# A two-layer trunk kernel: 24 score tiles of the dense expert stage computed before its loop, and a new split of the work in the gate stage

### Which function is being tuned?

```python
def one(xt):
    q = (xt @ wq).reshape(t, PEER_HEADS, 2, PEER_DKEY // 2)          # 8 heads, 2 x 128
    s1 = einsum('thd,nd->thn', q[:, :, 0], subkeys[0])               # 128 first keys
    s2 = einsum('thd,nd->thn', q[:, :, 1], subkeys[1])               # 128 second keys
    v1, i1 = top_k(s1, 16); v2, i2 = top_k(s2, 16)
    cand = v1[..., :, None] + v2[..., None, :]
    cidx = i1[..., :, None] * 128 + i2[..., None, :]
    sc, pos = top_k(cand, 16)                                        # of 256 pairs
    ids = take_along_axis(cidx, pos)
    g = softmax(sc)
    a = gelu(einsum('thkd,td->thk', u_tab[ids], xt))                 # 16384 experts, D = 1024
    return einsum('thk,thkd->td', g * a, v_tab[ids])
x = x + g2 * peer(h2, ...)     # g2, shifts and scales come from silu(cond) @ w_mod + b_mod
```

### Which lines change?

Score tiles, with the loads and splits of u, become a class of their own with a ring of 32 gelu results. Of the 24 tiles computed before the expert stage, eight lie beside the queries, seven beside the choice of the best pairs, nine in the gate stage; the expert stage computes six more before its loop, whose turn s then computes tile s + 30. GpSimd makes the low parts of u for tiles 0 to 9 and 17 to 25, VectorE the others. In the gate stage the 12 groups of scaled rows that GpSimd made go to VectorE. All gates are stored to memory, in eight blocks of 32 tokens (2 MB each) through three buffers, and come back in chunks of eight rows (1 MB). The two gate vectors that TensorE summed at the end of `key_scores` (`KEY_STEPS`) are summed by VectorE in the loop, which has 45 modulation steps instead of 27. Key units have two buffers for each part instead of three.

```diff
-KEY_STEPS = modulation_steps([(0, 5), (1, 5)])
-KEY_RING = RAW * UNIT // D
...
+ROW_PARTS = [(0, 5), (1, 5), (1, 2)]
+COLUMN_PARTS = [(1, 3), (1, 4)]
+EXPERT_STEPS = modulation_steps([*ROW_PARTS, *COLUMN_PARTS])
...
+U_RING = 4
+ACTS = 32
+AHEAD = ACTS - 2
+BESIDE_QUERIES = PH
+BESIDE_CHOICE = 7
+BESIDE_GATES = 9
+AFTER_KEYS = BESIDE_QUERIES + BESIDE_CHOICE
+AFTER_GATES = AFTER_KEYS + BESIDE_GATES
+assert AFTER_GATES <= AHEAD
+
...
+class Scores:
+
+
+    def __init__(self, nc, ctx, b, a):
+
+        sb = lambda n, s, dt=F32: ctx.enter_context(sbuf(nc, n, s, dt))
+        self.b, self.a = b, a
+        self.rows = sb("u_rows", [P, U_RING, D])
+        self.hi, self.lo = sb("u_hi", [P, 2, KD * P], F32R), sb("u_lo", [P, 2, KD * P], F32R)
+        self.acts = sb("expert_acts", [P, ACTS, TOK])
+        sems = ctx.enter_context(early(nc, U_RING + 4))
+        self.sems = self.high_made, self.low_made, self.scored, self.kept = sems[:4]
+        self.sems = sems
+        self.row_in = sems[4:]
+
+    def load(self, eng, those):
+
+        for e in those:
+            if e >= U_RING:
+                eng.wait_ge(self.low_made, e - U_RING + 1)
+            eng.dma_start(self.rows[:, e % U_RING, :], self.a["peer_u_turned"][e]).then_inc(self.row_in[e % U_RING], 16)
+
+    def high(self, act, e):
+
+        act.wait_ge(self.row_in[e % U_RING], 16 * (e // U_RING + 1))
+        if e >= 2:
+            act.wait_ge(self.scored, e - 1)
+        act.activation(self.hi[:, e % 2, :], self.rows[:, e % U_RING, :], ACT.Copy).then_inc(self.high_made, 1)
+
+    def low(self, eng, e):
+
+        eng.wait_ge(self.high_made, e + 1)
+        if e:
+            eng.wait_ge(self.low_made, e)
+        eng.tensor_tensor(self.lo[:, e % 2, :], self.rows[:, e % U_RING, :], self.hi[:, e % 2, :].bitcast(F32),
+                          ALU.subtract).then_inc(self.low_made, 1)
+
+    def score(self, pe, out, e):
+
+        b = self.b
+        pe.wait_ge(self.low_made, e + 1)
+        if e >= 2:
+            pe.wait_ge(self.kept, e - 1)
+        for k in range(KD):
+            c = slice(k * P, k * P + P)
+            last = product(pe, out, self.hi[:, e % 2, c], self.lo[:, e % 2, c],
+                           b.hhi[:, k, 0:TOK], b.hlo[:, k, 0:TOK], k == 0, k == KD - 1)
+        last.then_inc(self.scored, 1)
+
+    def keep(self, act, out, e, weighed=None):
+
+        act.wait_ge(self.scored, e + 1)
+        if e >= ACTS:
+            act.wait_ge(weighed, e - ACTS + 1)
+        act.activation(self.acts[:, e % ACTS, :], out, ACT.Gelu_apprx_tanh).then_inc(self.kept, 1)
+
...
+                u.load(sp, range(U_RING))
                 for n in range(RAW, PH):
                     wait_split(sp, n - RAW)
                     key_load(b, a, l, landed, sp, n)
-                for n in range(len(KEY_STEPS)):
-                    if n < KEY_RING:
-                        wait_split(sp, PH - RAW + n * D // UNIT)
-                    load_modulation(sp, a, rows, KEY_STEPS, n, gate_in, gate_used)
+                    u.load(sp, [n])
+                u.load(sp, range(PH, AFTER_KEYS + U_RING))
 
             @block.gpsimd
...
+                    u.low(pool, n - NORM_AHEAD)
+                for e in range(PH - NORM_AHEAD, BESIDE_QUERIES + 2):
+                    u.low(pool, e)
...
+                    if g == 0:
+                        u.high(act, 0)
+                        u.high(act, 1)
...
+                    if g % 2:
+                        u.keep(act, pu[:, g // 2 % 2, 0:TOK], g // 2)
+                        u.high(act, g // 2 + 2)
+                for e in range(BESIDE_QUERIES, AFTER_KEYS):
+                    u.keep(act, pu[:, e % 2, 0:TOK], e)
+                    u.high(act, e + 2)
+                    if e == BESIDE_QUERIES:
+                        choice.exponentials(act, 0)
+                for n in range(1, choice.decisions):
                     choice.exponentials(act, n)
-                for i, gate in enumerate(key_places(b)):
-                    act.wait_ge(gate_used, MOD_STEPS * (i + 1))
-                    act.activation(gate, sums[i][:, :, :].rearrange("p c n -> p (c n)"), ACT.Copy)\
-                        .then_inc(gate_kept, 1)
...
+                rows_left = list(range(BESIDE_QUERIES + 2, AFTER_KEYS + 2))
+
+                def next_low():
+                    if rows_left:
+                        u.low(dve, rows_left.pop(0))
+
+                dve.wait_ge(split, PH - NORM_AHEAD)
                 for n in range(choice.decisions):
-                    choice.decide(dve, b, link, n)
+                    choice.decide(dve, b, link, n, next_low)
                     choice.second_keys(dve, n)
+                    next_low()
                     if n:
                         choice.finish(dve, link, n - 1)
                 choice.finish(dve, link, choice.decisions - 1)
+                while rows_left:
+                    next_low()
...
-                score(G - 1)
-                pe.wait_ge(spread, 1)
-
-                pe.wait_ge(q_copied, G)
-                for n, (i, _, _, k) in enumerate(KEY_STEPS):
-                    pe.wait_ge(gate_in[n % KEY_RING], 16 * (n // KEY_RING + 1))
-                    for c in range(2):
-                        cs = slice(c * 512, c * 512 + 512)
-                        if k < KD:
-                            last = pe.matmul(sums[i][:, c, :], condition[:, k, :], rows[:, n % KEY_RING, cs],
-                                             start=(k == MOD_BLOCKS[0]), stop=(k == MOD_BLOCKS[-1]),
-                                             skip_group_check=True)
-                        else:
-                            last = pe.matmul(sums[i][:, c, :], b.ones[0:1, :], rows[0:1, n % KEY_RING, cs],
-                                             start=False, stop=False, skip_group_check=True)
-                    last.then_inc(gate_used, 1)
-                pe.wait_ge(gate_kept, 1)
+                    if g == G - 1:
+                        score(g)
+                    if g % 2:
+                        u.score(pe, pu[:, g // 2 % 2, 0:TOK], g // 2)
+                for e in range(BESIDE_QUERIES, AFTER_KEYS):
+                    u.score(pe, pu[:, e % 2, 0:TOK], e)
                 choice.turn(pe, b)
...
+V_RING = 4
+GATE_BLOCK = 32
+GATE_BLOCKS = TOK // GATE_BLOCK
+GATE_BUFFERS = 3
+CHUNK = 8
+CHUNKS = 2
...
-    first_by_pool = [g for g in range(NG) if g % 16 in (1, 5, 9)]
-    first_by_dve = [g for g in range(NG) if g not in first_by_act and g not in first_by_pool]
-
-    R1, R1A, R1P, R2 = 3, 2, 2, 4
+    first_by_dve = [g for g in range(NG) if g not in first_by_act]
+
+    after = [(7 * j + 6) | 1 for j in range(BESIDE_GATES)]
+    assert after[-1] < NG
+
+    R1, R1A, R2 = 3, 2, 4
...
-                for j in range(len(first_by_pool)):
-                    plain_first_rows(pool, first_pool, first_made_pool, first_by_pool, R1P, j)
+                for e in range(AFTER_KEYS + 2, AFTER_GATES + 2):
+                    u.low(pool, e)
 
             @block.sync
             def _(sp):
-                sp.wait_ge(stored, PAIRS // 2)
-                for q in range(4):
-                    store_gates(b, sp, 0, q, b.gm0[:, QK * q:QK * q + QK, :], gates_out)
-
-                for q in range(4):
-                    if quarter_rows(0, q):
-                        sp.wait_ge(gates_out[q], 16)
-                        first_loads(sp, q)
+                first_u = AFTER_KEYS + U_RING
+                u.load(sp, range(first_u, first_u + 2))
+                for e in range(V_RING):
+                    load_v(b, a, l, sp, e, v_in)
+                for block in range(GATE_BLOCKS):
+                    i = block % GATE_BUFFERS
+                    sp.wait_ge(stored, PER_BLOCK * (block + 1))
+                    sp.dma_start(b.gates[block], gate_buffer(b, i)).then_inc(gates_out[i], 16)
+                    if block:
+                        u.load(sp, [first_u + 1 + block])
...
+                    if g in after:
+                        e = AFTER_KEYS + after.index(g)
+                        u.score(pe, pu[:, e % 2, 0:TOK], e)
...
+                    block, place = divmod(pair, PER_BLOCK)
+                    i, n = block % GATE_BUFFERS, 2 * GROUP * place
                     act.wait_ge(summed, 2 * pair + 2)
+                    if place == 0 and block >= GATE_BUFFERS:
+
+                        act.wait_ge(gates_out[i], 16 * (block // GATE_BUFFERS))
                     src = ps[:, pair % PS].rearrange("p g (n i) -> p i (g n)", n=GROUP)
-                    for gm, first_key, end in kept_in[t]:
-                        last = act.activation(gm[:, :, n:n + 2 * GROUP], src[:, first_key:end, :], ACT.Copy)
-                    last.then_inc(stored, 1)
+                    act.activation(gate_buffer(b, i)[:, :, n:n + 2 * GROUP], src, ACT.Copy).then_inc(stored, 1)
 
                     for j, before in enumerate(first_by_act[:-R1A]):
                         if before // 2 == pair:
```

(206 more changed lines are left out.)

168 lines of the change are left out of this document (34 added, 134 removed).

### What did one profiled run look like?

The page is one execution under the profiler, slowest core; times in us unless marked ns, Lnnn a source line. Parts: engine busy times, 40 slices in busy tenths (PEclk is TensorE's granted clock), DMA queues, the critical chain, the costliest instruction groups (busy, mean ns, idle before and its releaser), DMA issues. The chain is left out here.

```text
span 1899.2 us, 24408 instructions; the slowest of 8 cores (1882.4 to 1899.2 us)
## 1 busy us (share of the span) xinstructions
PE 1666.3 (88%) x8971; PEld 1363.3 (72%) x8971; DVE 1250.5 (66%) x2304; ACT 790.9 (42%) x1241; POOL 300.5 (16%) x275
## 2 busy tenths in 40 slices
PE   2889888998978889999999999999989988876755
PEld 2777667877937789999999999999978866652111
DVE  5565775665999755566666666664664567778844
ACT  1322644333218644444444444444442365542101
POOL 0250030003408400000000000000003120027550
PEclk7788988888889999999999999999998898898797
DMA  9674434662330897777777777765435435739995
GB/s 287 215 251 150 157 106 176 234 232 89 105 100 11 278 301 236 239 230 238 245 231 235 243 232 238 230 202 169 138 126 190 165 132 186 285 132 313 321 331 183
DMA packets 110432, 387.40 MB, mean 204 GB/s; under 512 B 18945, under 2 KB 30505, under 8 KB 96489
## 3 DMA queue, kind: packets, MB, share of 16 engines
q1 hardware_dynamic: 84089, 316.60, 50.2%
q0 software_dynamic: 15120, 55.06, 8.8%
q10 hardware_dynamic: 11104, 14.17, 2.5%
HBM read 368.80 MB, written 19.09 MB: 204 GB/s over the span
## 5 line engine op out<-in xcount | busy, mean ns | idle before, releaser
L221 PE MATMUL ps_act<-h_hi,u_hi 128*128 128x256 f32 x1024 | 292.4, 286 | 5.9 <-DVE u_lo L2720 5.9
L222 PE MATMUL ps_act<-h_lo,u_hi 128*128 128x256 f32 x1024 | 291.3, 284 | 0.0
L223 PE MATMUL ps_act<-h_hi,u_lo 128*128 128x256 f32 x1024 | 291.2, 284 | 0.0
L235 ACT ACTIVATE w_high<-w_raw 128x2048 fp32r<-128x2048 f32 x93 | 177.9, 1916 | 247.1 <-PE proj_acc L223 130.4
L245 DVE TENSOR_TENSOR w_low<-w_raw,w_high 128x2048 fp32r<-128x2048 f32 x90 | 209.6, 2339 | 101.8 <-ACT w_high L235 57.7
L221 PEld LDWEIGHTS ps_act<-h_hi,u_hi 128*128 128x128 f32 x1024 | 197.8, 193 | 11.6 <-DVE u_lo L2720 6.3
L222 PEld LDWEIGHTS ps_act<-h_lo,u_hi 128*128 128x128 f32 x1024 | 197.9, 193 | 5.6 <-issue 0.7
L2746 DVE TENSOR_TENSOR v_lo<-gates_tile,v_hi 128x1024 fp32r<-128x1024 f32 x128 | 156.9, 1226 | 68.1 <-ACT v_hi L2704 68.1
L221 PE MATMUL expert_acc<-v_hi,w_hi 128*128 128x512 f32 x512 | 200.9, 392 | 0.1
L222 PE MATMUL expert_acc<-v_lo,w_hi 128*128 128x512 f32 x512 | 200.7, 392 | 0.0
L223 PE MATMUL expert_acc<-v_hi,w_lo 128*128 128x512 f32 x512 | 199.2, 389 | 0.0
(11 more groups left out here) (414 smaller groups left out, 3254.9 us busy)
## 6 DMA issues: line engine op xcount, KB each, us to landing
w_raw<-w_in_units_in SPq DMA_DIRECT2D x64, 1024.0 KB, 7.4
gates_tile<-peer_u_turned_in SPq DMA_DIRECT2D x128, 512.0 KB, 4.5
gates_tile<-peer_v_in SPq DMA_DIRECT2D x128, 512.0 KB, 4.4
w_raw<-w_mod_in SPq DMA_DIRECT2D x24, 512.0 KB, 4.6
w_raw<-w_branch_units_in SPq DMA_DIRECT2D x12, 1024.0 KB, 6.3
gates_tile_later<-w_mod_in SPq DMA_DIRECT2D x24, 512.0 KB, 5.7
gates_tile<-gate_scratch ACTq DMA_DIRECT2D x20, 512.0 KB, 6.4
proj<-w_mod_in SPq DMA_DIRECT2D x16, 512.0 KB, 8.4
```

The source lines that it names most:

```text
L221: pe.matmul(out, ah, bh, start=first, stop=False, skip_group_check=True)
L222: pe.matmul(out, ah, bl, start=False, stop=False, skip_group_check=True)
L223: return pe.matmul(out, al, bh, start=False, stop=last, skip_group_check=True)
L235: act.activation(b.whi[:, n % b.spl, :], b.wraw[:, raw, :], ACT.Copy).then_inc(high, 1)
```

### What were the times without the change?

| measured | value |
|---|---|
| median of 3 runs | 1907.28 us (1903.61 to 2019.23) |
| the profiled execution | 1900.82 us; span of its slowest core 1899.2 us |
| PE / DVE / ACT / POOL busy | 1666.3 / 1250.5 / 790.9 / 300.5 us |
| `key_scores`, first high part to VectorE's last reduction | 453.7 to 566.5 us |
| gate stage, VectorE's first rows to TensorE's last matmul | 568.6 to 653.1 us |
| first matmul of the weighed sum over experts | 677.7 us |
| VectorE takes the last sum | 1394.4 us |
| high part of u, 128x1024 (L2678, ACT) x128 | 1053 ns |
| low part of u (L2720, DVE) x128 | 1225 ns |
| gelu of a score tile (L2684, ACT) x128 | 385 ns |
| high part of a key unit, 128x2048 (L1883, ACT) x7 | 1908 ns |
| gates from memory (ACT queue) x20, 512 KB | 6.4 us to landing |

### What was predicted before the run?

TensorE was taken to bound the loop, VectorE the key and gate stages. Key stage plus 41, gate stage plus 23 and loop minus 86 gave minus 22 of 1907, or 1885; expected 1886 us, range 1858 to 1914.

### What happened to the run time?

Run time went up by 1.7%.

The changed kernel takes 1941.45 us (median) against 1906.68 us before, ratio 1.0168 with a 95% interval of 1.0140 to 1.0196: 32 us slower. The medians are those of all runs, and every ratio and its interval here, also the 32 us, come from the runs in which no die fell to a lower clock. The forecast was 1886 us.

What follows compares the result with a forecast made beforehand.

Steps and rivals of the forecast that it cites:

- the circle: Key stage: each key unit waits through gelu, high parts, low parts and tile, 13.6 us with hand-overs instead of about 7.5.
- three terms: Whole kernel: key stage plus 41 us, gate stage plus 23, loop minus 86.
- the third term: Stretch from the end of the gates to the last sum: 655 us instead of 741, minus 86.
- Key stage, forecast plus 41: Key stage: last query scores near 556 instead of 524, plus 32 us; seven low parts on VectorE add 9.
- the price of the tile: Key stage: one score tile in the round of hand-overs was put at 2.87 us.
- The seven low parts on VectorE: Key stage: seven low parts at 1.23 us each on VectorE add 9 us.
- Gate stage, forecast plus 23: Gate stage: VectorE and TensorE both near 98 us, 108 with waits between three engines, where it took 84.5.
- forecast minus 86: End of the gates to last sum: 630 us of tiles and sums, 655 with start and tail, against 741.
- 21 us ahead of the first sum: Before the loop's first sum: last 2 MB store and first 1 MB load must land; about seven tiles fill the time.
- 18 further modulation steps of VectorE: Loop: VectorE's 18 further modulation steps were said to fit into the turns.
- the gate-row matmuls that left the key stage: Key stage: these matmuls were said to be off the path, since VectorE worked to 566.5.
- The forecast's way to a slower kernel: Gate stage takes 125 us as tiles break its rhythm, gates' store and load 40: 1921 us; over 2% slower given 0.08.

### Why was the prediction wrong?

The prediction had the circle itself and the sign of each of its three terms right. Its two costs were too small, by 19 and 8 us, and its saving too large, by 26. That turned a forecast gain of 22 us into a loss of 32. What the circle and the low parts on GpSimd cost was tested by runs; the parts of the third term were read from the trace alone.

**The main cause** of the slower kernel is the order of ScalarE's work beside the queries. Each key unit's high part waits there behind the gelu and the high part of u, so that ScalarE, GpSimd (4.57 and 2.35 us) and TensorE (the tile) work one behind the other, 15.3 us a pair of queries, with TensorE busy 13.5 of 20 us. With the next unit's high part put ahead of the gelu, all else equal, a pair took 9.5 us, the key stage 29 us less, and the ratio to the kernel before fell from 1.0168 to 1.0032. Without the eight tiles beside the queries the ratio was 1.0069: they cost 41 us where they stand and save 21 in the loop.

**Key stage, forecast plus 41, measured plus 60.** The forecast added up one round of the circle (gelu, two high parts, two low parts, the tile) to 13.6 us, and 13.3 us was measured when the clock stayed up. What failed first is the price of the tile in it: 2.87 us was taken from the loop, where TensorE never rests. In the circle it sits idle for 3.4 to 3.5 us, the granted clock then falls from 1.00 to 0.50, and the tile took 5.3 us in one round and 4.5 in the next. The first five rounds took 76.2 us against 5 x 13.6, that is 8 us more, some 2.5 of them in the round in which TensorE also sums columns. With six matmuls on constants in the idle time the tile took 3.0 us, the same five rounds 70.5 us, and the key stage 168.7 instead of 175.3 us. About 6 us more are the start: ScalarE waited 4.4 and 1.5 us for the first rows of u, and so copied the first queries at 463.4 instead of 459.0 and the second at 470.1 instead of 463.4.

The rest, some 5 us, fits a step that the forecast put at nothing, the price of GpSimd's low parts for VectorE. VectorE's groups of sums of key scores took 4.3, 4.3, 6.5 and 2.2 us instead of 0.82 each. The third with its low parts (start us, us), and a group in the kernel before, where none of the four fell beside a low part:

```profile
552.38 4.58 POOL L1945 TENSOR_TENSOR w_low<-w_raw,w_high 128x2048 fp32r<-128x2048 f32 x1 [7.91 <-ACT w_high L1957]
555.46 6.50 DVE L1712 TENSOR_TENSOR sums<-best_keys 128x64 f32<-128x64 f32 x8
556.92 4.88 POOL L1872 TENSOR_TENSOR u_lo<-u_rows,u_hi 128x1024 fp32r<-128x1024 f32 x2
```

```profile
510.84 0.82 DVE L1712 TENSOR_TENSOR sums<-best_keys 128x64 f32<-128x64 f32 x8
```

From 552.6 us to the start of the choice at 583.6 VectorE waited for no other engine, so the last two groups, 7 us too long together, lay on the path. This is read from the trace; no run moved these low parts alone. The seven low parts on VectorE took 8.6 us of its time, where 9 were forecast.

**Gate stage, forecast plus 23, measured plus 31.** The forecast gave VectorE 48 more rows and TensorE nine tiles, which brings both near 98 us, and 10 us for waits between the engines. This load was foreseen, the stretching was not: GpSimd's low parts were taken as free for VectorE, and each held up the VectorE instruction beside it. Six second-key rows took 3.06 instead of 1.21 us and two groups of four scaled rows 3.14 and 3.20 instead of 1.10: 15 us in eight places. The runs bound what it is worth. With the low parts on VectorE, which is 11 us more work for it, the stage took 107.2 instead of 115.8 us; with the old split (GpSimd scaled rows, VectorE low parts) it took 101.2 us and the ratio was 1.0110.

GpSimd's scaled rows hardly did this: in the kernel before the slowest of 32 second-key rows took 1249 ns with GpSimd busy 17.5 of 20 us, and with the old split 1342 ns. The Trainium skill, SBUF — State Buffer, "Who interferes with whom", says that a tensor_tensor of VectorE with both inputs in SBUF contends with a GpSimd instruction that reads SBUF, and that the port pair they share is an exclusive lock. The trace agrees for GpSimd's two-input low parts (the VectorE row ended 1.08 us behind GpSimd's end, about as long as it takes by itself), but not for GpSimd's one-input scaled rows, which took 1.31 us each and lengthened a second-key row by 0.13 us at most.

**From the last gate matmul to the last sum, forecast minus 86, measured minus 60.** The forecast summed 97 tiles at 2.87 us and 128 sums at 2.75 (630 us), 21 us ahead of the first sum and a few for the end. Twelve us were lost ahead of the first sum, 33.5 us where 21 were forecast for the store and the load of the gates (start us, us):

```profile
745.90 0.32 SPq L2558 DMA_DIRECT2D gate_scratch<-w_raw  x1
746.26 6.65 SPq L1858 DMA_DIRECT2D u_rows<-peer_u_turned_in  x3
...
753.23 1.49 SPq L2652 DMA_DIRECT2D w_raw<-gate_scratch  x2
```

```profile
771.52 1.06 ACT L1865 ACTIVATE u_hi<-u_rows 128x1024 fp32r<-128x1024 f32 x1 [2.21 <-DMA u_rows<-peer_u_turned_in]
```

```profile
775.08 0.42 DVE L2757 TENSOR_TENSOR weights<-expert_acts,w_raw 128x256 f32<-128x256 f32 x1
```

The store was through at 753.2, and the two chunks of gates landed 11.3 and 16.5 us behind their issue. The first was there near 764.5, 20 us behind the last gate matmul, so the 21 us were right for what they priced. What the forecast left out is that VectorE weighs the first block only behind the low parts of tiles 30 and 31. Their rows of u were issued from 759.2 on, behind the 2 MB of chunks, and the first landed 12.3 us later. So the weighing began at 775.1. This is read from the trace; no run moved those loads. In the loop itself, 647.5 us from the first sum to the last where 630 and a few were forecast, the last 30 turns take 3.00 us and not 2.75, since the circle of VectorE and ScalarE (weights, their high part, high part of v, low part of v, the next weights) is a little longer than a sum. Low parts of v of two following turns:

```profile
1365.68 1.23 DVE L2767 TENSOR_TENSOR v_lo<-v_rows,v_hi 128x1024 fp32r<-128x1024 f32 x1 [0.53 <-ACT v_hi L2737]
...
1368.68 1.23 DVE L2767 TENSOR_TENSOR v_lo<-v_rows,v_hi 128x1024 fp32r<-128x1024 f32 x1 [0.53 <-ACT v_hi L2737]
```

That is 8 us. TensorE's column sums and the spreading of three gate vectors, 3.6 and 6.1 us busy, weren't in the sum at all; the kernel before had 3.6 and 2.4 us of them in its loop.

**What held.** The loop stayed bound by TensorE (200 of 200 us), the 18 further modulation steps of VectorE cost nothing visible there, and the gate-row matmuls that left the key stage were off the path by the trace of the kernel before (they ended at 537.7, VectorE worked on to 566.5). The forecast's way to a slower kernel named the gate stage's rhythm; it was the lesser part of the loss.

### What carries over to other kernels?

When work is put into a stage ahead of a full loop, follow one round of the hand-overs and ask which order puts its steps in a row. Here the forecast had added them up (13.6 us), and did not ask whether they had to follow each other: no step took over 5.3 us, but the order on ScalarE put six of them one behind the other, and moving one instruction ahead of the two that wait for TensorE gave back 26 of 32 us. Price such a round at the clock that TensorE will have behind its wait, not at that of a full loop. Before giving GpSimd a two-input elementwise operation, look whether VectorE's instructions beside it keep their length, the small ones too.

### What did the runs show of the hardware?

A GpSimd tensor_tensor of 128x1024 (2.35 us) held up a VectorE tensor_tensor of 128x1024 for its whole rest (3.06 instead of 1.21 us) and four tensor_scalar of 128x128 too (3.14 instead of 1.10 us), and once it was itself held up (3.06 instead of 2.35 us). Eight small VectorE tensor_tensor (128x64 and less) took 6.5 us together instead of 0.82 beside three GpSimd low parts. A GpSimd tensor_scalar of 128x128 hardly stretched VectorE's tensor_tensor of 128x1024 (1209 to 1249 ns in the kernel before, up to 1342 ns with the old split in the changed one).

TensorE's granted clock was 0.50 for about 5 us behind an idle time of 3.5 us, and 1.00 from gelu to gelu when six matmuls of 128x256 (12 instructions in the trace) filled most of that time. In the run with twelve of them it was neither, but a steady 0.81, already ahead of the twelve (482 to 484 us) and through them (the third number from the end), at which one of the instructions took 437 ns:

```profile
485.00:489.00 4.00, 4.00 (x17) 3.40 (x16) 3.93 (x14) 0.00 (x0) 2.69 (x2) 0.81 0.12 8
```

Why it stood at that value was not settled; the changed kernel itself shows 0.81 from 762 to 768 us.
